# S5 state groups of a hybrid decoder step: tensor hooks by pairs of groups instead of single groups

## The diff under test

The input hook and the output hook handle groups 2p and 2p + 1 in one call, with the two groups alternating inside each of the loops over real and imaginary part. The input hook waits for both groups of the pair before it, the output hook for all four parts of its own pair. Input hooks stand after slabs 15, 17, 20, 22, ... and output hooks after slabs 20, 22, 25, ..., 37. VectorE's wait for its input now counts pairs.

```diff
@@ -753,36 +753,44 @@
                 r = 32 * (j % 4)
                 return bT[r:r + 32, i, j // 4, :], r
 
-            def s5_in(j):
-
-                if j >= 2:
-                    pe.wait_ge(*at("s5_turned", 2 * (j - 1)))
+            def s5_in(pair):
+
+                j0 = 2 * pair
+                if pair > 0:
+                    pe.wait_ge(*at("s5_turned", 2 * j0))
                 else:
                     pe.wait_ge(*at("s5_bus", 4))
                 for i in range(2):
-                    l, r = s5_lhs(i, j)
-                    q = pe.matmul(B[4 + j % 2][:, i * NP:(i + 1) * NP], lhsT=l, rhs=uT[r:r + 32, j // 4, 0:NP],
-                                  start=True, stop=True, tile_position=(r, 0))
+                    for j in (j0, j0 + 1):
+                        l, r = s5_lhs(i, j)
+                        q = pe.matmul(B[4 + j % 2][:, i * NP:(i + 1) * NP], lhsT=l, rhs=uT[r:r + 32, j // 4, 0:NP],
+                                      start=True, stop=True, tile_position=(r, 0))
                 q.then_inc(S("s5_in"), 1)
 
-            def s5_out(j):
-
-                jt, r = j // 4, 32 * (j % 4)
+            def s5_out(pair):
+
+                j0 = 2 * pair
+                jt = j0 // 4
                 bk = B[6 + jt % 2]
-                if j % 4 == 0 and jt >= 2:
+                if j0 % 4 == 0 and jt >= 2:
                     pe.wait_ge(*at("s5_yd", jt - 1))
-                if j == 0:
+                if pair == 0:
                     pe.wait_ge(*at("s5_bus", 4))
                     pe.wait_ge(*at("s5_hs", 1))
+                pe.wait_ge(*at("s5_h", 2 * j0 + 4))
                 for i in range(2):
-                    pe.wait_ge(*at("s5_h", 2 * j + i + 1))
-                    q = pe.matmul(bk[r:r + 32, 0:NP], lhsT=cT[:, i, jt, r:r + 32], rhs=hri[:, j % 2, i, :],
-                                  start=i == 0, stop=i == 1, tile_position=(0, r))
-                q.then_inc(S("s5_h_used"), 1)
+                    for j in (j0, j0 + 1):
+                        r = 32 * (j % 4)
+                        q = pe.matmul(bk[r:r + 32, 0:NP], lhsT=cT[:, i, jt, r:r + 32], rhs=hri[:, j % 2, i, :],
+                                      start=i == 0, stop=i == 1, tile_position=(0, r))
+                        if i == 1:
+                            q.then_inc(S("s5_h_used"), 1)
                 for i in range(2):
-                    q = pe.matmul(bk[r:r + 32, NP:T], lhsT=cT[:, i, jt, r:r + 32], rhs=hsr[:, i, j, :],
-                                  start=i == 0, stop=i == 1, tile_position=(0, r))
-                if j % 4 == 3:
+                    for j in (j0, j0 + 1):
+                        r = 32 * (j % 4)
+                        q = pe.matmul(bk[r:r + 32, NP:T], lhsT=cT[:, i, jt, r:r + 32], rhs=hsr[:, i, j, :],
+                                      start=i == 0, stop=i == 1, tile_position=(0, r))
+                if j0 % 4 == 2:
                     q.then_inc(S("s5_y"), 1)
 
             def conf_sum(name, src, bk):
@@ -892,11 +900,11 @@
                                 q = pe.matmul(B[4 + r][:, c0:c0 + NS], lhsT=l, rhs=uT[row:row + 32, jt, NP:T],
                                               start=True, stop=True, tile_position=(row, 0))
                         q.then_inc(S("s5_bus_mm"), 1)
-                for j in range(SJ):
-                    if x == S5_AT + 5 * j // 4:
-                        s5_in(j)
-                    if x == S5_AT + 4 + 5 * j // 4:
-                        s5_out(j)
+                for pair in range(SJ // 2):
+                    if x == S5_AT + 5 * pair // 2:
+                        s5_in(pair)
+                    if x == S5_AT + 5 + 5 * pair // 2:
+                        s5_out(pair)
                 if x in (GLU_AT, GLU_AT + 1):
                     glu(2 * (x - GLU_AT))
                     glu(2 * (x - GLU_AT) + 1)
@@ -2197,7 +2205,7 @@
 
 
             for j in range(SJ):
-                v.wait_ge(*at("s5_in", j + 1))
+                v.wait_ge(*at("s5_in", j // 2 + 1))
                 ps = v3(B[4 + j % 2][:, :], NP)
                 tt(tAB[:, 0, :, :], ps, tabC[:, j, :].unsqueeze(1).to_broadcast([P, 2, NP]), ALU.mult)\
                     .then_inc(S("s5_turned"), 1)
```

## What the kernel has to compute

```python
bu_re = jnp.einsum('blgh,gph->blgp', ug, bb_re)
bu_im = jnp.einsum('blgh,gph->blgp', ug, bb_im)
...
_, _, h_re, h_im = lax.associative_scan(_complex_affine_combine, (a_re, a_im, bu_re, bu_im), axis=1)
y = (jnp.einsum('blgp,ghp->blgh', h_re, c_re.astype(f32))
     - jnp.einsum('blgp,ghp->blgh', h_im, c_im.astype(f32)))
y = y.reshape(bt, L, D_B) + d.astype(f32) * uf
```

## Baseline

| | before |
|---|---|
| time, median of 3 runs | 1915.94 us (1915.48 to 1919.81) |
| time of the profiled execution | 1911.69 us |
| its span | 1909.6 us |
| TensorE matmul busy | 1861.8 us (97%) |
| VectorE busy | 1087.9 us (57%) |
| ScalarE busy | 703.9 us (37%) |
| GpSimd busy | 238.1 us (12%) |
| chain that ended last, TensorE's share | 85% |

### Profiler output for the unedited kernel

How to read it: one execution, slowest core, us unless ns; L and a number is a source line. 1 busy time by engine, 2 the same in 40 slices (tenths; PEclk the granted TensorE clock), 3 DMA queues, 4 the chain that set the end, 5 groups by cost and what they waited for, 6 DMA issues and landing times.

```text
span 1909.6 us, 32156 instructions
## 1 busy us (share of the span) xinstructions
PE 1861.8 (97%) x12350; PEld 1670.0 (87%) x12350; DVE 1087.9 (57%) x1923; ACT 703.9 (37%) x1051; POOL 238.1 (12%) x259
## 2 busy tenths in 40 slices
PE   7999999999999999999999999999999999999998
PEld 4866677777776999986699999999999999999997
DVE  4795697764445656444245655555555555455554
ACT  2100143543333434334234444333444445444444
POOL 1013300001115131000022200000000000003200
PEclk9999999999999999999999999999999999999999
DMA  6332353356565658547745555555555555554453
GB/s 208 100 99 89 90 197 115 106 176 190 173 188 174 228 165 286 165 175 268 274 151 161 152 166 164 162 163 163 163 164 164 164 154 157 164 163 157 161 165 105
DMA packets 157954, 316.45 MB, mean 166 GB/s; under 512 B 16938, under 2 KB 39482, under 8 KB 152931
## 3 DMA queue, kind: packets, MB, share of 16 engines
q1 hardware_dynamic: 136146, 296.01, 49.6%
q10 hardware_dynamic: 21723, 19.27, 3.2%
HBM read 300.78 MB, written 14.89 MB: 165 GB/s over the span
## 4 chain that ended last, share of the span: by engine, by line
PE 85%; DVE 2%; DMA 2%; ACT 2%; POOL 1%; issue 1%; ACTq 0%; SPq 0%; DVEq 0%; POOLq 0%
PE bank L710 21%; PE bank L1147 19%; PE bank L1149 19%; PE bank L1148 19%; PE bank L1248 2%; PE bank L1260 1%; PE bank L764 1%; PE bank L779 1%; DMA out_s_ssd<-s 1%; PE bank L1270 1%; DMA xT<-x_spill 1%; DVE wlo L2483 1%; DMA kv<-in_cache_mem_v 0%; DVE raw_lo L2325 0%; PE bank L1102 0%
## 5 line engine op out<-in xcount | busy, mean ns | idle before, releaser
L1147 PE MATMUL bank<-hhi,whi 128*128 128x288 f32 x2128 | 632.5, 297 | 7.9 <-DVE wlo L2483 6.1
L1148 PE MATMUL bank<-hlo,whi 128*128 128x288 f32 x2128 | 629.0, 296 | 0.0
L1149 PE MATMUL bank<-hhi,wlo 128*128 128x288 f32 x2128 | 626.8, 295 | 0.0
L2483 DVE TENSOR_TENSOR wlo<-raw,whi 128x1024 fp32r<-128x1024 f32 (+1 forms) x270 | 330.7, 1226 | 382.2 <-ACT whi L1637 379.2
L1637 ACT ACTIVATE whi<-raw 128x1024 fp32r<-128x1024 f32 (+1 forms) x270 | 283.1, 1049 | 512.2 <-PE bank L1149 510.3
L1147 PEld LDWEIGHTS bank<-hhi,whi 128*128 128x128 f32 x2128 | 399.7, 188 | 9.6 <-DVE wlo L2483 7.0
L1149 PEld LDWEIGHTS bank<-hhi,wlo 128*128 128x128 f32 x2128 | 402.0, 189 | 0.0
L1148 PEld LDWEIGHTS bank<-hlo,whi 128*128 128x128 f32 x2128 | 400.6, 188 | 0.1
L710 PE MATMUL bank<-hT,raw 128*128 128x288 f32 x1024 | 262.7, 415 | 1.2 <-DVE hT L1975 1.2
L710 PEld LDWEIGHTS bank<-hT,raw 128*128 128x128 f32 x1024 | 195.4, 194 | 60.1 <-issue 7.4
L1147 PE MATMUL bank<-ahi,whi 128*128 128x288 f32 x688 | 204.1, 297 | 3.5 <-DVE alo L2723 1.6
(11 more groups left out here) (477 smaller groups left out, 2004.9 us busy)
## 6 DMA issues: line engine op xcount, KB each, us to landing
raw<-in_ffn_w_down SPq DMA_DIRECT2D x86, 512.0 KB, 3.8
raw<-in_ffn_w_gate SPq DMA_DIRECT2D x80, 512.0 KB, 3.6
raw<-in_ffn_w_up SPq DMA_DIRECT2D x80, 512.0 KB, 3.6
raw<-in_w_in SPq DMA_DIRECT2D x64, 512.0 KB, 3.6
raw<-in_xa_wk SPq DMA_DIRECT2D x32, 512.0 KB, 3.9
raw<-in_xa_wv SPq DMA_DIRECT2D x32, 512.0 KB, 4.6
raw<-in_w_out SPq DMA_DIRECT2D x32, 512.0 KB, 3.9
raw<-in_xa_wq SPq DMA_DIRECT2D x32, 512.0 KB, 3.9
```

Of the source, the lines that this page charges most:

```text
L1147: pe.matmul(out, lhsT=wh[:, wo:wo + P], rhs=xh, start=first, stop=False)
L1148: pe.matmul(out, lhsT=wh[:, wo:wo + P], rhs=xl, start=False, stop=False)
L1149: return pe.matmul(out, lhsT=wl[:, wo:wo + P], rhs=xh, start=False, stop=last)
L2483: tt(wlo[:, s % 2, wsl], raw[:, s % 4, wsl], whi[:, s % 2, wsl].bitcast(F32), ALU.subtract)\
```

## Expected

The prediction took TensorE to set the end of the S5 stretch, with hooks on its path. Saving 14.5 us, less 1, less 3.3 for the later start, gave some 10 us: 1905.5 us, range 1899 to 1913.

## Timing with the edit

The edit hardly moved the run time (-0.41%).

| | before | after |
|---|---|---|
| time, median of 20 runs each | 1917.74 us (1911.34 to 1928.22) | 1911.82 us (1901.37 to 1913.84) |
| ratio after / before | | 0.9959, 95% interval 0.9946 to 0.9973 |
| time of the profiled execution | 1911.69 us | 1912.47 us |
| its span and mean granted clock | 1909.6 us, 0.990 | 1910.4 us, 0.982 |

The change makes the kernel 0.41% faster, 7.9 us of 1917.7. The ratio goes by the means of the 20 runs (1918.6 and 1910.7 us); the medians are 5.9 us apart, since most runs of the changed kernel lie near the top of their range. The two profiled executions don't show that in their spans: the one of before is among its fastest, the one of after among its slower ones. So the spans are not compared, but stage by stage, with the clock beside them.

A forecast was written before the change was run, and what follows sets the result against it.

The forecast's parts named there:

- S5 is bound by TensorE, and hooks are on its path: S5 stretch: input-projection slabs follow on TensorE without idle; sixteen groups' hooks at 2.16 us take 34.6 us, all on the path.
- The hooks save 14.5 us: S5 hooks: pairing saves about 2 us per pair, 16 us over eight, taken as 14.5 because sample matmuls are short.
- The input hook that waits for VectorE starts 3.3 us later: Start of S5: the second pair also waits for VectorE's second turned group, ended at 129.19 us, not 125.91.
- The other side: neighbours don't overlap in this order: S5 hooks, rival: neighbouring tiles don't overlap; later start with longer idle and lower clock stays, 1920 us; no separate chance given.
- In the S5 loop VectorE needs about 6 us for a pair, so it makes no wait: Later S5 pairs: each has at least two slabs, 8.2 us, in which VectorE needs about 6 us.
- No further wait anywhere: After the first pair's wait in S5: "no further wait", so the sum held no term for another one.
- The rest of the kernel keeps its length: Stages outside S5: not stated in the prediction, whose sum was 14.5 less 1 less 3.3 us.

## Looking back

### Why the prediction was right on the total, and which of its steps were wrong

The prediction was 1905.5 us against 1915.94, a gain of 10.4 us. Measured were 7.9 us by the ratio (0.9959, 0.9946 to 0.9973), with a median of 1911.82 us, in the upper half of the forecast range of 1899 to 1913. The main cause of the faster time is the one that was named: two state groups in one hook (the small work that TensorE does after a slab of the input projection) occupy different row groups or column groups of TensorE and run at the same time. Before, a group's four input instructions took 1.05 us to the next slab; after, the eight of two groups take 1.07. In the stretch without idle time inputs fell from 15.68 to 8.40 us, prompt outputs from 14.23 to 7.10, sample outputs from 3.51 to 1.77, together 16.2 us. The Trainium skill, TensorE: Matmul & The Clock Gate, section "Why this matters for your kernels", says the same of matmuls of few rows or few columns in distinct row or column groups: they run concurrently. This trace agrees, with eight instructions in 1.07 us.

Step by step:

- **S5 is bound by TensorE, and hooks are on its path.** Right: TensorE had no idle time from the input hook behind its first wait for VectorE (125.96 us before, 130.24 after) to the end of the S5 hooks.
- **The hooks save 14.5 us.** Too small. The hooks gave 16.2 us, the short sample matmuls overlapping as well as the long ones, and half as many changes from hook to slab gave 2.4 us more, which the sum did not have (a slab alone takes 4.08 us, two in a row 7.96).
- **The input hook that waits for VectorE starts 3.3 us later.** Right: 130.24 us against 125.96, of which 1.0 us is that VectorE itself began 1.0 us later in this execution. With the first four groups hooked singly again the wait came back from 6.02 to 3.03 us, but only 0.9 us were won at the end of the stretch, since that adds a hook of 1.2 us and more time at the low clock.
- **The other side: neighbours don't overlap in this order.** It did not come, and the order turned out not to matter: with the two groups one after the other inside the hook, the eight instructions still took 1.07 us and the kernel 1909.26 us.
- **In the S5 loop VectorE needs about 6 us for a pair, so it makes no wait.** There was no wait, but by luck. VectorE was busy 9.96 us of the 10.10 that TensorE took for two slabs and a pair's hooks, and more than the 8.2 us that the prediction gave it. Groups follow 3.3 us apart on VectorE only at the start; later ones, with the results of GpSimd to add up too, take 5.0 to 5.2 us each.
- **No further wait anywhere.** This step failed. It looked at the S5 loop alone, not at what VectorE and ScalarE do next. TensorE came earlier to the slab that reuses the banks of the sixth column group. ScalarE had not emptied them, because it was held by VectorE's convolution and the memory tokens, and TensorE stood 2.79 us. With that evacuation put ahead of ScalarE's wait, the gap was gone and the next stage began 3.1 us earlier.
- **The rest of the kernel keeps its length.** This unspoken step held for the work and failed for the clock. From the key and value stage to the end all seven profiled executions took 1532.0 to 1533.9 us once the lost clock is taken off. But the mean granted clock fell from 0.9872 (64 runs) to 0.9844 (20 runs), 0.0028 of 1911 us or 5.3 us. At like clock the change is worth 13.3 us. Falls of the clock stand behind the hooks of another mixer in the next stage, each with a run of short matmuls: behind 29 of 56 such hooks in seven traces, and behind none of 16 once seven of the eight sample rows of the short product are left out. With that cut in both kernels the mean clocks were 0.0008 apart and the medians 11.2 us apart (1904.01 and 1892.84), but with 6 runs each this doesn't show that the 0.0028 come from these hooks.

The account: 16.1 us at the end of S5, less about 3 for the new wait, leaves 13.1; less 5.3 of clock, 7.8; measured 7.9. That the forecast came near is luck: a saving that was set too small stood against two losses that were left out.

What stays open is why the changed kernels have the lower clock, at work that they did not change. In single traces the loss from 390 to 640 us was 3.4 and 15.3 us before, and 13.7, 17.1, 3.4, 10.2 and 10.2 us in the change and four kernels near it, so either kernel can draw a good or a bad one, and these traces are too few to say where the mean differs. A fall behind a wait of 2.85 us, near 735 us, stands in all five of the changed kernels and in neither trace of before, but also in the kernel before with the seven sample rows left out, so it isn't the change's alone. That the stage now begins 12 us earlier and behind a wait of 2.8 us may be what shifts the odds, but that is only argued: without that wait the mean clock was 0.985, hardly higher.

### What to carry to other kernels

Matmuls that use only some row groups or column groups should stand next to others that use different ones; if both are in one hook, the order among them need not be designed. When a TensorE stretch gets shorter, look at the next places where another engine frees banks for it, not only at the handshakes of the stretch itself: here TensorE overran such a place by 2.8 us. Look at the busy time of the partner engine too: VectorE was left with 0.1 us of slack in 10.1. And before two traces of a kernel with clock falls are compared by span, take the lost clock out of each, or compare stage by stage; for the times of many runs, compare at like clock.

### What the runs showed of the hardware that was not expected

- Eight matmul instructions in two row groups took 1.07 us whether they alternated or came four and four, and in two column groups 0.89 us either way. The Trainium skill, TensorE: Matmul & The Clock Gate, section "Step-by-step: what each phase is for", says that matmuls stay in program order and only weight loads are pulled ahead. By that rule the second four, all behind the first four, would overlap just one of them, and an estimate for the hook is 1.7 us (seven steps of 0.22 and the 0.17 of the change to the slab). The measurement decides: 1.07 us, with the eight starts in four pairs, 0.013 us apart within a pair.
- A TensorE that is busy is not safe from a fall of the clock: behind a run of short matmuls (30 in 2.9 us, without a gap) the granted clock went to half for 6.6 us, while behind the same run elsewhere it stayed full. Over seven traces 29 of 56 such runs were followed by a fall, each worth 1.7 or 3.4 us. With 14 of the 16 shortest instructions left out it was none of 16.
- One kernel's times spread over 15 us and more, and the mean clock of each run explains most of it: 1911.5 us at 0.991, about 1926 us at 0.984.
